# Moving half of the one-hot row work of a PEER gate stage from VectorE to GpSimd

## The chip, the cores and the metric

The kernel runs on one core of a Trainium2 chip. The metric is the time on the device in microseconds (us): the median of three runs of the kernel before is 2217.02 us (2212.64 to 2217.63). What this kernel's measurement can tell from no change is about 0.3%, some 7 us.

## The reference

Two layers, each of a mixer (a short gated convolution beside a chunkwise mLSTM), a memory cross-attention, and a PEER feed-forward block; all in float32, 256 tokens, model width 1024. The change lies in the PEER block:

```python
def block(xb):
    q = (xb @ w_pq).reshape(PEER_BLOCK, P_HEADS, 2, P_HALF)
    sc = jnp.einsum('thpc,hpkc->thpk', q, sub_keys)
    sv, si = lax.top_k(sc, TOPK)
    cand = (sv[..., 0, :, None] + sv[..., 1, None, :]).reshape(PEER_BLOCK, P_HEADS, TOPK * TOPK)
    cid = (si[..., 0, :, None] * N_KEYS + si[..., 1, None, :]).reshape(PEER_BLOCK, P_HEADS, TOPK * TOPK)
    fv, fi = lax.top_k(cand, TOPK)
    eid = jnp.take_along_axis(cid, fi, axis=-1)
    g = jax.nn.softmax(fv.astype(jnp.float32), axis=-1).astype(xb.dtype)
    ue = jnp.take(u_experts, eid, axis=0)
    ve = jnp.take(v_experts, eid, axis=0)
    a = jax.nn.gelu(jnp.einsum('thkd,td->thk', ue, xb), approximate=False)
    return jnp.einsum('thk,thkd->td', g * a, ve)
```

Each token picks, in each of 8 heads, 16 of 128 x 128 = 16384 experts, and weighs them by g. An expert's number is row * 128 + column.

## The kernel before, in words

The kernel gathers nothing. It computes all 16384 experts for all 256 tokens, and multiplies by a gate that is zero where a token has not picked the expert. The gate is an array of 128 rows x 128 columns x 256 tokens, and is made by TensorE out of one-hot vectors: for one token the 128 picks (8 heads x 16) lie along the partitions, hot_row holds for each pick a row of 128 numbers that is g at the pick's row and zero elsewhere, hot_col one that is 1 at the pick's column. Their product over the picks is the token's 128 x 128 gate. g is held in two parts (gate2, a high part and the rest), so hot_row has two parts, and there are two products for each token.

All large products are made in three passes of float32r parts: weights arrive as slabs of 128 x 1024 numbers (512 KB) in a ring of four slots, ScalarE copies a slab to w_hi (L628 in this stage), and VectorE or GpSimd subtracts to get w_lo (L708, L446). For one slab TensorE then makes 24 products (L1087). ScalarE takes the result through Gelu to h_out (L624), and SyncE stores it to DRAM. Later these come back as h_in, GpSimd multiplies them by the gate (L464), and TensorE multiplies them into the output (L1342).

The stage that the change touches is the second half of the first expert product: slabs 64 to 127 of U (HOT_AT = 64). Beside each slab runs one group of four tokens, 64 groups in a layer, 128 in all. The loops are written out by hand on each engine, four groups to a turn (RING = 4), and the order on an engine is the order of the code:

- VectorE, for group n (hot_rows, L1027 to L1041): it waits until the hot_row of the group before is finished; row_is (L1029) compares the numbers 0 to 127 with the rows of four tokens, 128 x 512 elements, in bf16; it waits for gate_mm (the gate products of group n - 1 are made) and for row_is; hot_col (L1036) compares for the columns; hot_row (L1039) multiplies row_is by both parts of g, 128 x 1024 elements. Behind it comes the w_lo of the slab two places ahead (L708).
- TensorE: it waits for hot_col and hot_row, makes the eight gate products of the group (L1325), waits for the slab's w_lo, and makes the slab's 24 products (L1087).
- ScalarE: h_out and w_hi of the slab before, then the copy of the group's gate out of PSUM (L660).
- GpSimd: it took every second w_lo in the first half of the U slabs (POOL_LO), and in this stage it waits at L454 for the last hot_row.

hot_row, hot_col and row_is have one buffer each.

Of the kernel before, what the change touches and what calls it, by code (L numbers as in the profile page):

```python
# [96 lines left out]
EXP_AT = 52  # L97
POOL_LO = (1, 3)
H_SLOTS = 2
TEMPS = 88  # L100
# [27 lines left out]
def trunk(nc, x, mem, slabs, params, sub_keys, out):  # L128
    ctx = ExitStack()
    with ctx:  # L130
# [5 lines left out]
        def at(name, offset, shape, dt=FP32):  # L136
            return nc.alloc_sbuf_tensor_at(name, shape, dt, offset=offset)
# [34 lines left out]
        wif_lo = sb("wif_lo", [P, KB, 8], F32R)  # L172
        row_is = at("row_is", par_at, [P, 4, P], BF16)
        assert top[0] - par_at >= 4 * P * 2
# [85 lines left out]
        def sem(name):  # L260
            return ctx.enter_context(nc.semaphore(name))
# [28 lines left out]
        sc_mm, sc_evac, fin_ready, gexp_ready = sem("sc_mm"), sem("sc_evac"), sem("fin_ready"), sem("gexp_ready")  # L290
        decoded, ret_mm = sem("decoded"), sem("ret_mm")
        y_ready, y_act_ready, y_mm = sem("y_ready"), sem("y_act_ready"), sem("y_mm")
        hot_col_ready, row_is_ready = sem("hot_col_ready"), sem("row_is_ready")
        hot_row_ready = sem("hot_row_ready")
        gate_mm, gate_copied = sem("gate_mm"), sem("gate_copied")
# [90 lines left out]
        def _(pool):  # L386
# [39 lines left out]
            with pool.Fori(0, DEPTH) as layer:  # L426
# [16 lines left out]
                def lo_part(at0, g, j):  # L443

                    pool.wait_ge(hi_ready, layer * SLABS + at0 + g * RING + j + 1)
                    nc.gpsimd.tensor_tensor(w_lo[:, j].rearrange("p k c -> p (k c)"), raw[:, j, :],  # L446
                                            w_hi[:, j].rearrange("p k c -> p (k c)").bitcast(FP32),
                                            ALU.subtract).then_inc(lo_ready[j], 1)

                with pool.Fori(0, HOT_AT // RING - 1) as g:  # L450
                    for j in POOL_LO:
                        lo_part(U_AT + RING, g, j)

                pool.wait_ge(hot_row_ready, (layer + 1) * GROUPS + 1)  # L454
# [13 lines left out]
        def _(act):  # L468
# [66 lines left out]
            with act.Fori(0, DEPTH) as layer:  # L535
# [112 lines left out]
                nc.scalar.activation(g_exp[:], g_exp[:], ACT.Exp).then_inc(gexp_ready, 1)  # L648
                experts(EXP_AT, HOT_AT - RING - EXP_AT)
                for j in range(RING - 1):  # L650
                    gelu_out(HOT_AT - RING, 0, j)

                with act.Fori(0, GROUPS // RING) as g:
                    for s in range(RING):

                        gelu_out(HOT_AT - (0 if s else RING), g, (s - 1) % RING)

                        act.wait_ge(gate_mm, layer * GROUPS + g * RING + s + 2)
                        settle(act)
                        nc.scalar.activation(gate[:, :, ds(g * (4 * RING) + 4 * s, 4)],  # L660
                                             ps[:, 4 + s, :].rearrange("p (t i) -> p i t", t=4),
                                             ACT.Copy).then_inc(gate_copied, 1)
                gelu_out(HOT_AT, U_SLABS // RING - HOT_AT // RING - 1, RING - 1)

# [37 lines left out]
        def _(dve):  # L702
# [72 lines left out]
            with dve.Fori(0, DEPTH) as layer:  # L775
# [240 lines left out]
                dve.wait_ge(ret_mm, layer + 1)  # L1016
                step.mark(nc.vector.tensor_copy(rowT[:], ps[:, 4, 0:T]))
                step.mark(nc.vector.tensor_copy(colT[:], ps[:, 4, T:2 * T]))
# [6 lines left out]
                def hot_rows(n):  # L1025

                    dve.wait_ge(hot_row_ready, layer * GROUPS + n + 1)  # L1027
                    settle(dve)
                    nc.vector.tensor_tensor(row_is[:], iota[:].unsqueeze(1).to_broadcast([P, 4, P]),  # L1029
                                            rowT[:, ds(n * 4, 4)].unsqueeze(2).to_broadcast([P, 4, P]),  # L1030
                                            ALU.is_equal).then_inc(row_is_ready, 1)

                    dve.wait_ge(gate_mm, layer * GROUPS + n + 1)
                    dve.wait_ge(row_is_ready, layer * GROUPS + n + 1)
                    settle(dve)
                    nc.vector.tensor_tensor(hot_col[:], iota[:].unsqueeze(1).to_broadcast([P, 4, P]),  # L1036
                                            colT[:, ds(n * 4, 4)].unsqueeze(2).to_broadcast([P, 4, P]),
                                            ALU.is_equal).then_inc(hot_col_ready, 1)
                    nc.vector.tensor_tensor(hot_row[:], row_is[:].unsqueeze(1).to_broadcast([P, 2, 4, P]),  # L1039
                                            gate2[:, :, ds(n * 4, 4)].bitcast(FP32).unsqueeze(3).to_broadcast([P, 2, 4, P]),  # L1040
                                            ALU.mult).then_inc(hot_row_ready, 1)  # L1041

                with dve.Fori(0, GROUPS // RING) as g:
                    for j in range(RING):
                        hot_rows(g * RING + j)
                        lo_part(layer, U_AT + HOT_AT + (j + 2) // RING * RING, g, (j + 2) % RING)

# [368 lines left out]
```

## Time and profile before

| | |
|---|---|
| median of three runs | 2217.02 us |
| the profiled execution | 2217.02 us, span 2215.4 us |
| TensorE products (PE) | 2147.8 us busy, 97% |
| VectorE (DVE) | 1684.5 us busy, 76% |
| ScalarE (ACT) | 1099.4 us busy, 50% |
| GpSimd (POOL) | 526.5 us busy, 24% |
| row_is, x128 | 0.686 us (median) |
| hot_col, x128 | 0.692 us (median) |
| hot_row, x128 | mean 1.219 us |
| w_lo on VectorE, x620 | mean 1.269 us |
| w_lo on GpSimd, x60 | mean 2.725 us |

PEld is TensorE's loading of weights, which overlaps PE. A busy share over the whole span hides the stages: the touched stage lies from about 501 to 742 us and from about 1600 to 1841 us. Durations in the trace reach from an instruction's start on its engine to its end, and instructions on one engine can overlap by about 0.1 us, so that the distance from start to start is what a busy engine costs. An instruction that stands blocked after its start shows a longer duration.

### The profile page before, as it was taken

What the parts mean: (1) busy time and instruction counts of PE and PEld (TensorE: products, weight loads), DVE (VectorE), ACT (ScalarE), POOL (GpSimd) and SP (SyncE); (2) the same over time, 40 slices, a digit from 0 to 9 for tenths busy, and PEclk for the clock granted to TensorE, in tenths of its full rate; (3) what the DMA queues carried; (4) which work ended last, traced back from release to release, by engine and by line L of the source; (5) the groups of instructions that cost most, each with busy time, mean ns of one, the idle gap of its engine ahead of it and who ended that gap; (6) DMA issues with size and microseconds to landing.
All of it is one profiled execution on the core that took longest, in us unless ns stands there. A gap on an engine that the chain in (4) does not pass through costs nothing. (4 is left out here: it accounts for less than half of the span.)

```text
span 2215.4 us, 46520 instructions
## 1 busy us (share of the span) xinstructions
PE 2147.8 (97%) x14712; PEld 2000.2 (90%) x14712; DVE 1684.5 (76%) x2413; ACT 1099.4 (50%) x1651; POOL 526.5 (24%) x401
## 2 busy tenths in 40 slices
PE   6999999999999899999999999999999998999998
PEld 6999999999999788888789989999999997888886
DVE  6665657999999677777675746689999996776766
ACT  6545544454444455455464545444444444445454
POOL 2110124450000144433330102244300002334432
PEclk9999999999999999999999999999999999999999
DMA  5444556665555677777644454566655556777774
GB/s 191 153 153 152 167 188 228 226 207 181 175 171 175 211 240 241 243 239 241 216 143 133 166 168 160 194 227 220 205 173 173 175 174 218 242 242 239 243 240 164
DMA packets 173976, 437.43 MB, mean 197 GB/s; under 512 B 19360, under 2 KB 84896, under 8 KB 172752
## 3 DMA queue, kind: packets, MB, share of 16 engines
q1 hardware_dynamic: 173232, 432.09, 59.2%
q0 software_dynamic: 672, 4.39, 0.5%
q8 instruction: 44, 0.72, 0.1%
q14 instruction: 28, 0.23, 0.0%
HBM read 399.70 MB, written 36.70 MB: 197 GB/s over the span
## 5 line engine op out<-in xcount | busy, mean ns | idle before, releaser
L708 DVE TENSOR_TENSOR w_lo<-raw,w_hi 128x1024 fp32r<-128x1024 f32 x620 | 785.0, 1269 | 405.2 <-ACT w_hi L676 195.0
L1087 PE MATMUL ps<-act_hi,w_hi 128*128 128x256 f32 x2880 | 827.5, 287 | 10.2 <-DVE w_lo L708 7.0
L1087 PE MATMUL ps<-act_lo,w_hi 128*128 128x256 f32 x2880 | 817.5, 284 | 0.0
L1087 PE MATMUL ps<-act_hi,w_lo 128*128 128x256 f32 x2880 | 817.3, 284 | 0.0
L1087 PEld LDWEIGHTS ps<-act_hi,w_hi 128*128 128x128 f32 x2880 | 555.2, 193 | 12.9 <-issue 5.5
L1087 PEld LDWEIGHTS ps<-act_hi,w_lo 128*128 128x128 f32 x2880 | 555.4, 193 | 0.1
L1087 PEld LDWEIGHTS ps<-act_lo,w_hi 128*128 128x128 f32 x2880 | 554.8, 193 | 0.0
L676 ACT ACTIVATE w_hi<-raw 128x1024 fp32r<-128x1024 f32 x248 | 263.2, 1061 | 338.3 <-PE ps L1342 330.4
L1342 PE MATMUL ps<-w_hi,act_hi 128*128 128x512 f32 x1024 | 400.4, 391 | 13.3 <-DVE act_lo L1053 13.3
L1342 PE MATMUL ps<-w_lo,act_hi 128*128 128x512 f32 x1024 | 400.0, 391 | 0.0
L1342 PE MATMUL ps<-w_hi,act_lo 128*128 128x512 f32 x1024 | 399.6, 390 | 0.0
L464 POOL TENSOR_TENSOR h_in<-h_in,gate 128x256 f32<-128x256 f32 x256 | 271.8, 1062 | 421.5 <-DMA h_in<-h_park 421.5
L624 ACT ACTIVATE h_out<-ps 128x256 f32<-128x256 f32 x256 | 98.5, 385 | 437.1 <-PE ps L1087 423.0
L628 ACT ACTIVATE w_hi<-raw 128x1024 fp32r<-128x1024 f32 x256 | 269.1, 1051 | 0.0
L1342 PEld LDWEIGHTS ps<-w_hi,act_hi 128*128 128x128 f32 x1024 | 193.2, 189 | 54.0 <-DVE act_lo L1053 13.7
L1342 PEld LDWEIGHTS ps<-w_hi,act_lo 128*128 128x128 f32 x1024 | 193.3, 189 | 40.3
L1342 PEld LDWEIGHTS ps<-w_lo,act_hi 128*128 128x128 f32 x1024 | 193.3, 189 | 39.9
L446 POOL TENSOR_TENSOR w_lo<-raw,w_hi 128x1024 fp32r<-128x1024 f32 x60 | 163.5, 2725 | 243.9 <-ACT w_hi L628 243.9
L478 ACT ACTIVATE w_hi<-raw 128x1024 fp32r<-128x1024 f32 x168 | 176.9, 1053 | 62.9 <-PE ps L1087 42.5
L1053 DVE TENSOR_TENSOR act_lo<-h_in,act_hi 128x256 fp32r<-128x256 f32 x256 | 197.5, 772 | 8.0 <-ACT act_hi L668 8.0
L1039 DVE TENSOR_TENSOR hot_row<-row_is,gate 128x1024 fp32r<-128x1024 bf16 x128 | 156.1, 1219 | 0.0
L1325 PE MATMUL ps<-hot_row,hot_col 128*128 128x128 f32 x1024 | 129.8, 269 | 2.0 <-DVE hot_row L1039 2.0
(234 smaller groups left out, 2107.7 us busy)
## 6 DMA issues: line engine op xcount, KB each, us to landing
raw<-slabs SPq DMA_DIRECT2D x684, 512.0 KB, 3.5
h_park<-h_out SPq DMA_DIRECT2D x256, 128.0 KB, 1.7
h_in<-h_park SPq DMA_DIRECT2D x256, 128.0 KB, 3.8
memT<-mem POOLq DMA_DIRECT2D x2, 1024.0 KB, 6.5
skT<-sub_keys POOLq DMA_DIRECT2D x2, 1024.0 KB, 6.8
x_park<-xT SPq DMA_DIRECT2D x2, 1024.0 KB, 5.3
xT<-x_park SPq DMA_DIRECT2D x2, 1024.0 KB, 6.4
xT<-x SPq DMA_DIRECT2D x1, 1024.0 KB, 4.8
```

What stands on the lines that cost most here:

```text
L446: nc.gpsimd.tensor_tensor(w_lo[:, j].rearrange("p k c -> p (k c)"), raw[:, j, :], w_hi[:, j].rearrange("p k c -> p (k c)").bitcast(FP32), ...
L464: nc.gpsimd.tensor_tensor(h_in[:, j:j + 1, :], h_in[:, j:j + 1, :], gate[:, ds(g * RING + j, 1), :], ALU.mult).then_inc(gated_ready, 1)
L478: nc.scalar.activation(w_hi[:, j].rearrange("p k c -> p (k c)"), raw[:, j, :], ACT.Copy).then_inc(hi_ready, 1)
L624: nc.scalar.activation(h_out[:, j % H_SLOTS:j % H_SLOTS + 1, :], ps[:, j:j + 1, 0:T], ACT.Gelu).then_inc(act_evac, 1)
L628: nc.scalar.activation(w_hi[:, j].rearrange("p k c -> p (k c)"), raw[:, j, :], ACT.Copy).then_inc(hi_ready, 1)
L676: nc.scalar.activation(w_hi[:, j].rearrange("p k c -> p (k c)"), raw[:, j, :], ACT.Copy).then_inc(hi_ready, 1)
L708: nc.vector.tensor_tensor(w_lo[:, j].rearrange("p k c -> p (k c)"), raw[:, j, :], w_hi[:, j].rearrange("p k c -> p (k c)").bitcast(FP32), ...
L1039: nc.vector.tensor_tensor(hot_row[:], row_is[:].unsqueeze(1).to_broadcast([P, 2, 4, P]), gate2[:, :, ds(n * 4, 4)].bitcast(FP32).unsqueeze ...
L1053: nc.vector.tensor_tensor(act_lo[:, j:j + 1, :], h_in[:, j:j + 1, :], act_hi[:, j:j + 1, :].bitcast(FP32), ALU.subtract).then_inc(ga_ready, 1)
L1087: last = nc.tensor.matmul(ps[:, j, 0:T], w[:, j, k, :], a[:, k, :], start=(k == 0 and i == 0), stop=(k == KB - 1 and i == 2))
L1325: last = nc.tensor.matmul(ps[:, 4 + s, i * P:(i + 1) * P], hot_col[:, i, :], hot_row[:, part, i, :], start=(part == 0), stop=(part == 1))
L1342: last = nc.tensor.matmul(ps[:, 2 * b + half, :], a[:, j, b * P:(b + 1) * P], w[:, j, 4 * half:4 * half + 4, :].rearrange("p k c -> p (k c)"),
```

## The change

GpSimd gets a loop over the 64 groups. In it, it subtracts the rows of four tokens from the numbers 0 to 127 into row_off (bf16, in the place where row_is was); the difference is zero exactly where row_is was one. In the second group of each four it also makes the w_lo of slot 3, which VectorE leaves out. VectorE makes hot_col as before, waits for row_off, and makes hot_row in two instructions, one for each part of g, each of which compares row_off with zero and multiplies. ScalarE's loop is written from another start; the order of its instructions stays.

```diff
--- before.py
+++ after.py
@@ -96,6 +96,7 @@
 RET_AT = 62
 EXP_AT = 52
 POOL_LO = (1, 3)
+HOT_POOL_LO = 3
 H_SLOTS = 2
 TEMPS = 88
 LO_EVERY = 4.25
@@ -170,7 +171,7 @@
         par = sb("par", [P, N_PARAM])
         wif_hi = sb("wif_hi", [P, KB, 8], F32R)
         wif_lo = sb("wif_lo", [P, KB, 8], F32R)
-        row_is = at("row_is", par_at, [P, 4, P], BF16)
+        row_off = at("row_off", par_at, [P, 4, P], BF16)
         assert top[0] - par_at >= 4 * P * 2
         rowT = sb("rowT", [P, T])
         colT = sb("colT", [P, T])
@@ -288,10 +289,9 @@
         xs_mm, nmax_ready, exp_ready, prob_ready = sem("xs_mm"), sem("nmax_ready"), sem("exp_ready"), sem("prob_ready")
         pt_mm, pt_dve, pt_act, xo_mm = sem("pt_mm"), sem("pt_dve"), sem("pt_act"), sem("xo_mm")
         sc_mm, sc_evac, fin_ready, gexp_ready = sem("sc_mm"), sem("sc_evac"), sem("fin_ready"), sem("gexp_ready")
-        decoded, ret_mm = sem("decoded"), sem("ret_mm")
+        decoded, ret_mm, cols_ready = sem("decoded"), sem("ret_mm"), sem("cols_ready")
         y_ready, y_act_ready, y_mm = sem("y_ready"), sem("y_act_ready"), sem("y_mm")
-        hot_col_ready, row_is_ready = sem("hot_col_ready"), sem("row_is_ready")
-        hot_row_ready = sem("hot_row_ready")
+        hot_col_ready, row_off_ready, hot_row_ready = sem("hot_col_ready"), sem("row_off_ready"), sem("hot_row_ready")
         gate_mm, gate_copied = sem("gate_mm"), sem("gate_copied")
         gated_ready, ga_hi_ready, ga_ready = sem("gated_ready"), sem("ga_hi_ready"), sem("ga_ready")
         settled = sem("settled")
@@ -450,6 +450,20 @@
                 with pool.Fori(0, HOT_AT // RING - 1) as g:
                     for j in POOL_LO:
                         lo_part(U_AT + RING, g, j)
+
+                pool.wait_ge(cols_ready, layer + 1)
+                pool.wait_ge(x_parked, layer * 16 + 16)
+                settle(pool)
+                with pool.Fori(0, GROUPS // RING) as g:
+                    for j in range(RING):
+
+                        pool.wait_ge(hot_row_ready, layer * GROUPS + g * RING + j + 1)
+                        settle(pool)
+                        nc.gpsimd.tensor_tensor(row_off[:], iota[:].unsqueeze(1).to_broadcast([P, 4, P]),
+                                                rowT[:, ds(g * (4 * RING) + 4 * j, 4)].unsqueeze(2).to_broadcast([P, 4, P]),
+                                                ALU.subtract).then_inc(row_off_ready, 1)
+                        if j == 1:
+                            lo_part(U_AT + HOT_AT, g, HOT_POOL_LO)
 
                 pool.wait_ge(hot_row_ready, (layer + 1) * GROUPS + 1)
                 settle(pool)
@@ -646,21 +660,17 @@
                 experts(RING, EXP_AT - RING)
                 act.wait_ge(fin_ready, layer + 1)
                 nc.scalar.activation(g_exp[:], g_exp[:], ACT.Exp).then_inc(gexp_ready, 1)
-                experts(EXP_AT, HOT_AT - RING - EXP_AT)
-                for j in range(RING - 1):
-                    gelu_out(HOT_AT - RING, 0, j)
+                experts(EXP_AT, HOT_AT - EXP_AT)
 
                 with act.Fori(0, GROUPS // RING) as g:
                     for s in range(RING):
-
-                        gelu_out(HOT_AT - (0 if s else RING), g, (s - 1) % RING)
 
                         act.wait_ge(gate_mm, layer * GROUPS + g * RING + s + 2)
                         settle(act)
                         nc.scalar.activation(gate[:, :, ds(g * (4 * RING) + 4 * s, 4)],
                                              ps[:, 4 + s, :].rearrange("p (t i) -> p i t", t=4),
                                              ACT.Copy).then_inc(gate_copied, 1)
-                gelu_out(HOT_AT, U_SLABS // RING - HOT_AT // RING - 1, RING - 1)
+                        gelu_out(HOT_AT, g, s)
 
                 def gated_hi(g, j):
 
@@ -1014,7 +1024,7 @@
                 while due[0] < HOT_AT:
                     next_lo()
                 dve.wait_ge(ret_mm, layer + 1)
-                step.mark(nc.vector.tensor_copy(rowT[:], ps[:, 4, 0:T]))
+                nc.vector.tensor_copy(rowT[:], ps[:, 4, 0:T]).then_inc(cols_ready, 1)
                 step.mark(nc.vector.tensor_copy(colT[:], ps[:, 4, T:2 * T]))
                 step.link(nc.vector.tensor_copy(gate2[:, 0], ps[:, 5, 0:T]))
                 step.link(nc.vector.tensor_tensor(gate2[:, 1], ps[:, 5, 0:T], gate2[:, 0].bitcast(FP32), ALU.subtract))
@@ -1024,26 +1034,25 @@
 
                 def hot_rows(n):
 
-                    dve.wait_ge(hot_row_ready, layer * GROUPS + n + 1)
-                    settle(dve)
-                    nc.vector.tensor_tensor(row_is[:], iota[:].unsqueeze(1).to_broadcast([P, 4, P]),
-                                            rowT[:, ds(n * 4, 4)].unsqueeze(2).to_broadcast([P, 4, P]),
-                                            ALU.is_equal).then_inc(row_is_ready, 1)
-
                     dve.wait_ge(gate_mm, layer * GROUPS + n + 1)
-                    dve.wait_ge(row_is_ready, layer * GROUPS + n + 1)
                     settle(dve)
                     nc.vector.tensor_tensor(hot_col[:], iota[:].unsqueeze(1).to_broadcast([P, 4, P]),
                                             colT[:, ds(n * 4, 4)].unsqueeze(2).to_broadcast([P, 4, P]),
                                             ALU.is_equal).then_inc(hot_col_ready, 1)
-                    nc.vector.tensor_tensor(hot_row[:], row_is[:].unsqueeze(1).to_broadcast([P, 2, 4, P]),
-                                            gate2[:, :, ds(n * 4, 4)].bitcast(FP32).unsqueeze(3).to_broadcast([P, 2, 4, P]),
-                                            ALU.mult).then_inc(hot_row_ready, 1)
+                    dve.wait_ge(row_off_ready, layer * GROUPS + n + 1)
+                    settle(dve)
+                    for part in range(2):
+                        last = nc.vector.scalar_tensor_tensor(
+                            hot_row[:, part], row_off[:], 0.0,
+                            gate2[:, part, ds(n * 4, 4)].bitcast(FP32).unsqueeze(2).to_broadcast([P, 4, P]),
+                            ALU.is_equal, ALU.mult)
+                    last.then_inc(hot_row_ready, 1)
 
                 with dve.Fori(0, GROUPS // RING) as g:
                     for j in range(RING):
                         hot_rows(g * RING + j)
-                        lo_part(layer, U_AT + HOT_AT + (j + 2) // RING * RING, g, (j + 2) % RING)
+                        if (j + 2) % RING != HOT_POOL_LO:
+                            lo_part(layer, U_AT + HOT_AT + (j + 2) // RING * RING, g, (j + 2) % RING)
 
                 for j in (2, 3):
                     lo_part(layer, V_AT, 0, j)
```

GpSimd's stage in the program after, one turn of the loop (L457 to L472 of the changed kernel); before, nothing stood between L450 and L454:

```order
L462 ISA [waits hot_row_ready]
L462 TENSOR_TENSOR row_off<-iota,rowT 128x512
L460 REGISTER_ALU
L462 ISA [waits hot_row_ready]
L462 TENSOR_TENSOR row_off<-iota,rowT 128x512
L445 ISA
L446 TENSOR_TENSOR w_lo<-raw,w_hi 128x1024 [waits hi_ready]
L460 REGISTER_ALU
L462 ISA [waits hot_row_ready]
L462 TENSOR_TENSOR row_off<-iota,rowT 128x512
```

The four row_off of a turn are each behind a wait for the hot_row of the group before, and the w_lo of slot 3 stands between the second and the third.

VectorE before, one group and the w_lo behind it, the second of a turn:

```order
L1027 ISA
L1029 ISA [waits hot_row_ready]
L1029 TENSOR_TENSOR row_is<-iota,rowT 128x512
L1036 REGISTER_ALU [waits gate_mm,row_is_ready]
L1036 TENSOR_TENSOR hot_col<-iota,colT 128x512
L1039 REGISTER_ALU
L1039 TENSOR_TENSOR hot_row<-row_is,gate_72 128x1024
L707 REGISTER_ALU
L708 TENSOR_TENSOR w_lo<-raw,w_hi 128x1024 [waits hi_ready]
```

VectorE after, the same group and the start of the next:

```order
L1037 ISA
L1039 ISA [waits gate_mm]
L1039 TENSOR_TENSOR hot_col<-iota,colT 128x512
L1045 REGISTER_ALU [waits row_off_ready]
L1045 SCALAR_TENSOR_TENSOR hot_row<-row_off,gate_72 128x512
L1045 ISA
L1045 SCALAR_TENSOR_TENSOR hot_row<-row_off,gate_72 128x512
L1037 ISA
L1039 ISA [waits gate_mm]
L1039 TENSOR_TENSOR hot_col<-iota,colT 128x512
```

row_is has gone to GpSimd, hot_row is two instructions of 512 elements that wait for GpSimd, and no w_lo stands behind this group; behind the other three of a turn it still does.

## Rows read from the trace of the kernel before

**Rows 1.** Busy time of each engine in two stretches; the second is the touched stage:
```profile
core 0: us, PE busy (x) PEld busy (x) DVE busy (x) ACT busy (x) POOL busy (x), PEclk, DMA share, GB/s
360.00:400.00 40.00, 40.00 (x336) 40.00 (x335) 34.81 (x138) 18.36 (x28) 16.84 (x7) 1.00 0.71 226
640.00:680.00 40.00, 40.00 (x342) 40.00 (x341) 37.74 (x44) 19.73 (x33) 0.00 (x0) 1.00 0.52 167
```
**Rows 2.** Waits of PE, 420 to 760 us: in total, times, longest:
```profile
PE ps L1087 <- DVE w_lo L708: 3.4, 2, 1.7
PE ps L1325 <- DVE hot_row L1039: 1.0, 1, 1.0
```
**Rows 3.** Chain of waits in the stage: start, us, what:
```profile
1650.57 0.85 PE ps L1325 x8
1651.42 2.92 PE ps L1087 x24
```
**Rows 4.** Timeline of DVE, one period: start, us, engine, line, operation:
```profile
1649.04 1.22 DVE L1039 TENSOR_TENSOR hot_row<-row_is,gate 128x1024 fp32r<-128x1024 bf16 x1
1650.17 1.22 DVE L708 TENSOR_TENSOR w_lo<-raw,w_hi 128x1024 fp32r<-128x1024 f32 x1
1651.31 0.69 DVE L1029 TENSOR_TENSOR row_is<-iota,rowT 128x512 bf16<-128x512 f32 x1
1652.20 0.69 DVE L1036 TENSOR_TENSOR hot_col<-iota,colT 128x512 fp32r<-128x512 f32 x1 [0.21 <-DVE row_is L1029]
1652.81 1.22 DVE L1039 TENSOR_TENSOR hot_row<-row_is,gate 128x1024 fp32r<-128x1024 bf16 x1
```
**Rows 5.** Timeline of PE at the same place:
```profile
1654.09 0.97 PEld L1325 LDWEIGHTS ps<-hot_row,hot_col 128*128 128x128 f32 x8
1654.18 1.02 PE L1325 MATMUL ps<-hot_row,hot_col 128*128 128x128 f32 x8
```
**Rows 6.** Timeline of DVE, eight scalar_tensor_tensor alone, and beside GpSimd:
```profile
29.02 3.26 DVE L751 SCALAR_TENSOR_TENSOR xn<-xT,par,rstd_pre 128x256 f32<-128x256 f32 x8
57.68 5.30 DVE L751 SCALAR_TENSOR_TENSOR xn<-memT,par,rstd 128x256 f32<-128x256 f32 x8
```
**Rows 7.** Timelines of POOL and DVE in the routing of tokens:
```profile
453.29 4.14 POOL L446 TENSOR_TENSOR w_lo<-raw,w_hi 128x1024 fp32r<-128x1024 f32 x1 [1.41 <-ACT w_hi L628]
459.05 2.79 POOL L446 TENSOR_TENSOR w_lo<-raw,w_hi 128x1024 fp32r<-128x1024 f32 x1 [1.62 <-ACT w_hi L628]
...
452.88 2.28 DVE L993 TENSOR_TENSOR pick<-a_f,iota 128x2048 f32<-128x2048 f32 x1
455.19 4.38 DVE L1000 TENSOR_TENSOR pick<-pick,top_i 128x2048 f32<-128x2048 f32 x1
459.50 3.42 DVE L708 TENSOR_TENSOR w_lo<-raw,w_hi 128x1024 fp32r<-128x1024 f32 x1
```
**Rows 8.** Timelines of POOL and DVE in the expert output stage:
```profile
760.97 1.20 POOL L464 TENSOR_TENSOR h_in<-h_in,gate 128x256 f32<-128x256 f32 x1 [0.85 <-DMA h_in<-h_park]
...
760.34 1.23 DVE L708 TENSOR_TENSOR w_lo<-raw,w_hi 128x1024 fp32r<-128x1024 f32 x1
761.48 0.97 DVE L1053 TENSOR_TENSOR act_lo<-h_in,act_hi 128x256 fp32r<-128x256 f32 x1
```
**Rows 9.** Timelines of POOL and DVE, an input read by broadcast:
```profile
1572.48 2.39 POOL L446 TENSOR_TENSOR w_lo<-raw,w_hi 128x1024 fp32r<-128x1024 f32 x1 [0.96 <-ACT w_hi L628]
...
1572.53 4.49 DVE L993 TENSOR_TENSOR pick<-b_f,iota 128x2048 f32<-128x2048 f32 x1
```
**Rows 10.** Timeline of POOL, unblocked instructions of 1024 and 512 elements:
```profile
441.77 2.41 POOL L446 TENSOR_TENSOR w_lo<-raw,w_hi 128x1024 fp32r<-128x1024 f32 x1 [3.35 <-ACT w_hi L628]
...
21.98 1.30 POOL L415 TENSOR_TENSOR sq<-sq 128x512 f32<-128x512 f32 x1
```
**Rows 11.** Timelines at the end of the second stage, last hot_row and POOL's load:
```profile
1837.58 1.22 DVE L1039 TENSOR_TENSOR hot_row<-row_is,gate 128x1024 fp32r<-128x1024 bf16 x1
...
1839.54 0.60 POOL L456 DMA_DIRECT2D par<-params  x1 [247.57 <-DVE hot_row L1039]
```
**Rows 12.** Timeline of DVE at the start of the first stage:
```profile
500.72 0.69 DVE L1029 TENSOR_TENSOR row_is<-iota,rowT 128x512 bf16<-128x512 f32 x1
501.62 0.69 DVE L1036 TENSOR_TENSOR hot_col<-iota,colT 128x512 fp32r<-128x512 f32 x1 [0.21 <-issue]
```

## The prediction

> **What bounds the kernel now.** I read the busy shares of stretches first, then TensorE's waits, then the chain of waits, then the timeline of one period in the stage that the change touches. In this stage, the 64 "hot" groups of each layer, TensorE counts as busy for all 40 us of a stretch and VectorE for 37.7 [rows 1]. Over the whole of the first layer's stage TensorE waits only 1.0 us for hot_row, once, at the start [rows 2]. The chain runs through TensorE alone: 0.85 us for the eight gate products of a group and 2.92 us for the 24 products of a slab, 3.77 us together [rows 3]. But VectorE has no room either. Its starts in one period are hot_row, then w_lo 1.13 us later, row_is 1.14 later, hot_col 0.89 later (0.21 of it idle, for its own semaphore), and the next hot_row 0.61 later: 3.77 us as well [rows 4]. The hot_row that begins at 1652.81 ends at 1654.03 and TensorE loads hot_col at 1654.09 [rows 4, 5]. So VectorE sets the pace and TensorE runs just behind it. TensorE's own floor is near: where no gates are made it does 336 products in 40 us, 0.119 each [rows 1], so a group needs 0.85 + 24 x 0.119 = 3.71. At most 0.06 us a group, 128 x 0.06 = 8 us in all, can be won by relieving VectorE. GpSimd is idle in this stage, 0.00 us busy [rows 1].
>
> **The change part by part.** VectorE loses row_is in every group (0.60 and the idle 0.29 behind it) and one w_lo in four. It keeps hot_col. Its one hot_row of 1024 elements becomes two scalar_tensor_tensor of 512. GpSimd gains one row_off of 512 elements a group and one w_lo of 1024 in four groups. ScalarE's order of work stays the same but for being written in another loop, so it is priced at nothing.
>
> Price of the two new VectorE instructions: eight scalar_tensor_tensor of 256 elements take 3.26 us, 0.41 each or a little less from start to start [rows 6]. Starts behind w_lo (1024) and hot_col (512) lie 1.14 and 0.61 apart, 0.53 for 512 elements more [rows 4], so 256 more elements are 0.27, and one of 512 is about 0.67; two are 1.33. The bounds are 0.61 each, as hot_col, and 1.14, as the 1024 elements of w_lo. If nothing else mattered, VectorE would need per block of four groups 4 x (0.61 + 1.33) + 3 x 1.14 = 11.2 us, against 15.08 now.
>
> But something else matters: in this trace VectorE and GpSimd do not work side by side on such operands. The pick that starts at 455.19 takes 4.38 us instead of 2.28, and ends 2.14 after GpSimd's w_lo does (457.43). The w_lo of VectorE at 459.50 takes 3.42 and ends 1.08 after GpSimd's (461.84). GpSimd's own w_lo issued at 453.29 during a pick ends 2.27 after that pick (455.16) [rows 7]. In the expert output stage it is the same with small tiles: GpSimd's h_in ends 0.60 after VectorE's w_lo, and then act_lo ends 0.28 after h_in [rows 8]. An input read by broadcast does not escape: pick<-b_f,iota took 4.49 us behind a GpSimd instruction that began 0.05 earlier [rows 9]. Nor does scalar_tensor_tensor: eight of them took 5.30 instead of 3.26 while GpSimd scaled zT [rows 6]. The one waiting gets its turn after one instruction of the other [rows 7, 8]. Thus I add up the work of both engines.
>
> The Trainium skill says the same as a rule (SBUF — State Buffer, Who interferes with whom): a VectorE instruction with two SBUF inputs and a GpSimd instruction that reads SBUF exclude each other for the whole instruction. By it all of hot_col, hot_row and w_lo are held, and a rival in which only the plain w_lo is held drops out; the trace agrees, with the 4.49 us above.
>
> Prices under exclusion, between 256 and 1024 elements by the element: row_off ends 0.60 + 1.67/3 = 1.16 after VectorE lets go (alone it would take 1.30, as a 512-element add did [rows 10]); GpSimd's w_lo 2.27; hot_col ends 0.28 + 0.27 = 0.55 after GpSimd lets go. No row shows GpSimd reading one value 128 times over or writing bf16: the bounds are the 0.60 of 256 elements and the 2.27 of 1024.
>
> Now a period, from the end of hot_row. GpSimd's next row_off waits for that end, because row_off is a single buffer. VectorE's w_lo is already running (1.14). Behind it GpSimd has asked, and VectorE's hot_col has not: it waits for gate_mm, which comes 1.17 after hot_row (1655.20 against 1654.03 [rows 4, 5]). So row_off goes first (1.16), then hot_col (0.55), then the two halves of hot_row (1.33): 4.18 us. This holds for groups 0, 1 and 3 of each block. In group 1 GpSimd puts its w_lo between hot_col and hot_row, since nothing holds it back once row_off is done, and ScalarE's w_hi for that slot is finished before: 2.27 more, less 0.06 for the restart, 6.39. Group 2 has no w_lo ahead: GpSimd starts on the semaphore. How late is bounded by 0 and by the 0.74 from the last hot_row's end (1838.80) to the par load [rows 11]; I take 0.24, since that load has a loop's end and its own issue in it. Then 0.24 + 1.30 + 0.55 + 1.34 = 3.43. TensorE, at 3.71 a group, is late there by 0.3 and has caught up in the next.
>
> Sum: 4.18 + 6.39 + 3.43 + 4.18 = 18.18 us a block against 15.08, 3.10 more; 32 blocks give +99.2 us. At the start of each layer's stage row_is no longer stands in front of the first hot_col (0.90, 500.72 to 501.62 [rows 12]) while the two halves cost 0.19 more than hot_row: -0.7 twice, -1.4, within the 1.0 that TensorE waits there [rows 2]. The profiled execution took 2217.02 us (span 2215.4), which is also the median. 2217.0 + 99.2 - 1.4 = 2314.8, so 2315 us.
>
> A second rule would speak against the change. The Trainium skill (Vector Engine (DVE) Microarchitecture Reference, Points that are easy to get wrong) says that a scalar_tensor_tensor with two SBUF sources that aren't bf16 runs at half rate. Here one source, row_off, is bf16 and the other isn't; and the trace disagrees for the plain case, with 0.41 us for 256 elements from two f32 sources, where half rate would need 0.53 for the elements alone. By the rule, were it to hold here, each half would cost 0.53 more; that is rival 4, worked out from the row.
>
> **Rivals.**
> 1. The engines do work side by side here. For it: GpSimd's w_lo took its plain 2.41 in a stretch of VectorE's searches [rows 10]. Against it: rows 6 to 9. Then VectorE's 11.2 us a block and the chain hot_row, row_off, hot_row (0.24 + 1.30 + 1.33 = 2.9) fit under TensorE's 3.71: 2217.0 - 8 - 1.4 = 2208 us. This is the other side; it decides as soon as the exclusive sum of a block falls under 15.08.
> 2. Each of the five turns of GpSimd in a block costs about 0.25 more than the sum has: VectorE's restart on a semaphore, as the 0.21 behind row_is [rows 4], or hot_col getting ahead of row_off, so that hot_row then stands waiting. 5 x 0.25 x 32 = +40: 2355 us.
> 3. row_off is priced off the mark: as 256 elements, -0.56 x 128 = -72, 2243 us; as 1024, +1.11 x 128 = +142, 2457 us.
> 4. Half rate for the two new VectorE instructions: +0.53 x 8 x 32 = +136, 2451 us.
> (That TensorE's clock falls in the new pauses is no case of its own: the longest would be about 2.7 us, and the granted clock is 1.00 in the stretches of this stage [rows 1].)
>
> **How the numbers follow.** Forecast 0.59, with its own range 2290 to 2335; rival 2 0.22; rival 3 0.05 on the cheap side and 0.05 on the dear; rival 4 0.03; rival 1 0.06. The range 2275 to 2370 takes in the forecast and rival 2, and leaves out 0.19. This kernel can tell 0.3% (7 us) from nothing. Rival 1 lies just beyond that: 0.04 faster and 0.02 the same. All else is slower: 0.94.
>
> **What would show it.** In the changed profile TensorE should wait for hot_row about 18.18 - 14.84 = 3.3 us a block, over 100 us in total, most of it in one group of four. GpSimd's row_off should last 1.3 to 2.5 us by when it asks, its w_lo 2.3 to 3; the first half of hot_row in group 1 should show 2.5 us or more, and hot_col over 1 us in most groups. A block should repeat every 18.2 us. Row_off at 1.3, hot_col at 0.69 and a block at 14.9 would prove the sum of both engines wrong. A row_off that ends more than 1.3 after VectorE's w_lo would move the price of that term alone.

## The result: 64 us slower, where 98 were forecast

The changed kernel takes 2281.44 us (median of four runs, 2279.03 to 2285.06); the kernel before took 2217.32 beside it. The ratio is 1.0293, with a 95% interval of 1.0273 to 1.0315. The forecast was 2315 us with a range of 2275 to 2370. The direction came as forecast, and so did what causes the loss, VectorE and GpSimd holding each other up. The loss was a third smaller, 64 us in place of 98, and it arises in one group of four, where the prediction had some of it in the others too.

The profiled execution has a span of 2279.5 us, 64.1 more than before. The first view is again the busy time by stretch, in the same columns as [rows 1]: the stretch from 640 us, one from 650 inside it, the five microseconds from 662, and one microsecond of those.

```profile
640.00:680.00 40.00, 35.69 (x285) 35.08 (x284) 30.56 (x34) 17.39 (x29) 21.59 (x12) 0.96 0.47 150
650.00:660.00 10.00, 10.00 (x87) 10.00 (x86) 8.46 (x10) 4.50 (x8) 5.81 (x4) 1.00 0.56 174
662.00:667.00 5.00, 5.00 (x31) 5.00 (x32) 3.03 (x4) 0.60 (x1) 2.42 (x2) 0.66 0.38 131
663.00:664.00 1.00, 1.00 (x7) 1.00 (x7) 0.53 (x1) 0.57 (x1) 0.08 (x1) 0.50 0.99 311
```

TensorE now makes 285 products in 40 us, where it made 342, and VectorE is *less* busy too, 30.56 against 37.74: both wait. GpSimd works 21.59 us where it did nothing. From 662 to 667 us the granted clock is 0.66 on average, and from 663 to 664 it is 0.50.

TensorE's waits in the first layer, in the columns of [rows 2]:

```profile
PE ps L1334 <- DVE hot_row L1045: 25.1, 17, 1.9
PE ps L1096 <- DVE w_lo L718: 3.4, 2, 1.7
```

17 waits for 64 groups, 16 blocks of four: TensorE is late once in every four groups, by about 1.5 us, and once more at the start. The timelines of VectorE and GpSimd show which; they cover one block, that is one turn of the loops, four groups. The two halves of hot_row often stand in one row, "x2", from the first's start to the second's end:

```profile
641.44 3.48 DVE L1045 SCALAR_TENSOR_TENSOR hot_row<-row_off,gate 128x512 fp32r<-128x512 bf16 x2
646.33 0.69 DVE L1039 TENSOR_TENSOR hot_col<-iota,colT 128x512 fp32r<-128x512 f32 x1 [1.41 <-PE ps L1334]
646.94 1.29 DVE L1045 SCALAR_TENSOR_TENSOR hot_row<-row_off,gate 128x512 fp32r<-128x512 bf16 x2
648.14 1.22 DVE L718 TENSOR_TENSOR w_lo<-raw,w_hi 128x1024 fp32r<-128x1024 f32 x1
...
654.51 1.28 DVE L1045 SCALAR_TENSOR_TENSOR hot_row<-row_off,gate 128x512 fp32r<-128x512 bf16 x2
655.72 1.21 DVE L718 TENSOR_TENSOR w_lo<-raw,w_hi 128x1024 fp32r<-128x1024 f32 x1
657.65 0.73 DVE L1039 TENSOR_TENSOR hot_col<-iota,colT 128x512 fp32r<-128x512 f32 x1 [0.72 <-PE ps L1334]
658.30 3.48 DVE L1045 SCALAR_TENSOR_TENSOR hot_row<-row_off,gate 128x512 fp32r<-128x512 bf16 x2
...
641.14 2.63 POOL L446 TENSOR_TENSOR w_lo<-raw,w_hi 128x1024 fp32r<-128x1024 f32 x1 [0.17 <-ACT w_hi L642]
645.18 1.04 POOL L462 TENSOR_TENSOR row_off<-iota,rowT 128x512 bf16<-128x512 f32 x1 [1.41 <-DVE hot_row L1045]
656.05 1.78 POOL L462 TENSOR_TENSOR row_off<-iota,rowT 128x512 bf16<-128x512 f32 x1 [2.01 <-DVE hot_row L1045]
```

The hot_row at 641.44 takes 3.48 us instead of 1.28, since GpSimd's w_lo, issued at 641.14, holds it until 643.77. Its end at 644.92 releases TensorE. From 641.44 to the next such row at 658.30 a block takes 16.86 us, before 4 x 3.77 = 15.08. From end to end of hot_row the four groups take 5.99, 3.31, 3.78 and 3.78. TensorE's gate products start at 644.98, 648.85, 652.62 and 656.39, steps of 3.87, 3.77 and 3.77: behind the group that is held, the other three are not late.

Two stages have 30 full blocks from end to end of hot_row and twice three groups more (13.07 against 11.31): 30 x 1.78 + 2 x 1.76 = 57 us. The rest of the 64 is the clock. Four blocks take 18.35 to 18.40 us, and the last three groups of the second stage take 14.57 where others take 13.07. In these five the granted clock fell. TensorE's rows in one of them, from the gate products on (of a slab's 24 products four are shown):

```profile
661.84 1.39 PE L1334 MATMUL ps<-hot_row,hot_col 128*128 128x128 f32 x8 [1.51 <-DVE hot_row L1045]
663.35 0.41 PE L1096 MATMUL ps<-act_hi,w_lo 128*128 128x256 f32 x1
663.56 0.41 PE L1096 MATMUL ps<-act_lo,w_hi 128*128 128x256 f32 x1
663.77 0.41 PE L1096 MATMUL ps<-act_hi,w_hi 128*128 128x256 f32 x1
665.69 0.38 PE L1096 MATMUL ps<-act_hi,w_hi 128*128 128x256 f32 x1
```

Behind a pause of 1.51 us the products come every 0.21 us instead of every 0.12: the granted clock is at its lower level, 1.2 of 2.4 GHz, and a slab costs 1.5 us more. Five times 1.5 is 7.5 us. 57 + 7.5 = 64.5, and that is also what the trace has: from the end of the first hot_row of a stage to the end of the last, the two stages take 269.07 and 270.52 us, before 237.56 and 237.55.

### The profile page after: what moved, and what is told of

The parts are those of the page before. It is cut to its first block, busy times and chain, and to the rows that moved or that the text cites. A ratio compares the mean times of both kernels' runs of the same rounds, so it can differ in the third digit from the quotient of the medians.

```text
span 2279.5 us, 47074 instructions
## 1 busy us (share of the span) xinstructions
PE 2162.0 (95%) x14712; PEld 2007.9 (88%) x14712; DVE 1640.9 (72%) x2381; ACT 1104.3 (48%) x1653; POOL 807.3 (35%) x561
## 4 chain that ended last, share of the span: by engine, by line
PE 84%; DVE 10%; issue 4%; ACT 1%; POOL 1%; DMA 1%; DVEq 1%; POOLq 0%; ACTq 0%; SPq 0%; another core or an unknown queue 0%
PE ps L1096 42%; PE ps L1351 31%; PE ps L1334 5%; DVE hot_row L1045 5%; DVE w_lo L718 2%; PE ps L1256 2%; PE ps L1309 1%; PE ps L1246 1%; PE ps L1281 1%; DVE xn L761 1%; DVE pick L1003 0%; DVE hot_col L1039 0%; POOL sq L415 0%; ACT w_hi L492 0%; PE ps L1153 0%
## 5 line engine op out<-in xcount | busy, mean ns | idle before, releaser
L718 DVE TENSOR_TENSOR w_lo<-raw,w_hi 128x1024 fp32r<-128x1024 f32 x588 | 742.1, 1265 | 416.3 <-ACT w_hi L686 208.2
L478 POOL TENSOR_TENSOR h_in<-h_in,gate 128x256 f32<-128x256 f32 x256 | 261.3, 1021 | 434.1 <-DMA h_in<-h_park 434.1
L446 POOL TENSOR_TENSOR w_lo<-raw,w_hi 128x1024 fp32r<-128x1024 f32 x92 | 251.4, 2733 | 245.3 <-ACT w_hi L642 245.3
L462 POOL TENSOR_TENSOR row_off<-iota,rowT 128x512 bf16<-128x512 f32 x128 | 202.5, 1582 | 257.8 <-DVE hot_row L1045 252.9
L1045 DVE SCALAR_TENSOR_TENSOR hot_row<-row_off,gate 128x512 fp32r<-128x512 bf16 x256 | 234.5, 955 | 0.0
L1062 DVE TENSOR_TENSOR act_lo<-h_in,act_hi 128x256 fp32r<-128x256 f32 x256 | 188.7, 737 | 7.9 <-ACT act_hi L678 7.9
```

The source lines that it names most:

```text
L462: nc.gpsimd.tensor_tensor(row_off[:], iota[:].unsqueeze(1).to_broadcast([P, 4, P]), rowT[:, ds(g * (4 * RING) + 4 * j, 4)].unsqueeze(2).to ...
L478: nc.gpsimd.tensor_tensor(h_in[:, j:j + 1, :], h_in[:, j:j + 1, :], gate[:, ds(g * RING + j, 1), :], ALU.mult).then_inc(gated_ready, 1)
L718: nc.vector.tensor_tensor(w_lo[:, j].rearrange("p k c -> p (k c)"), raw[:, j, :], w_hi[:, j].rearrange("p k c -> p (k c)").bitcast(FP32), ...
L1045: last = nc.vector.scalar_tensor_tensor(hot_row[:, part], row_off[:], 0.0, gate2[:, part, ds(n * 4, 4)].bitcast(FP32).unsqueeze(2).to_broa ...
L1062: nc.vector.tensor_tensor(act_lo[:, j:j + 1, :], h_in[:, j:j + 1, :], act_hi[:, j:j + 1, :].bitcast(FP32), ALU.subtract).then_inc(ga_ready, 1)
```

## The experiments

All were timed beside the kernel before, which took 2217.63 us in the first four and 2217.43 in the last two.

### The w_lo of slot 3 back on VectorE

```diff
-                        if j == 1:
-                            lo_part(U_AT + HOT_AT, g, HOT_POOL_LO)
...
-                        if (j + 2) % RING != HOT_POOL_LO:
-                            lo_part(layer, U_AT + HOT_AT + (j + 2) // RING * RING, g, (j + 2) % RING)
+                        lo_part(layer, U_AT + HOT_AT + (j + 2) // RING * RING, g, (j + 2) % RING)
```

> The changed kernel with the w_lo of slot 3 back on VectorE; row_off stays on GpSimd, hot_row in two halves. Theory A (the exclusive sum, with the prices that the changed kernel showed: w_lo 1.14, row_off 0.91, hot_col 0.54, two halves 1.20, so 3.79 us a group, beside 3.77 for TensorE): every group takes 3.78 to 3.79, a block of four 15.1 to 15.2, and the time is 2217 to 2220 us, as before the change. No clock drop in the stage, since TensorE has no long pause. Rival B (the handshake with GpSimd is what costs, in each group): at least half of the 64 us stays, 2250 us or more.

Measured: 2218.13 us, ratio 1.0006 (0.9992 to 1.0020). Every block takes 15.15 us. Timelines of VectorE and GpSimd:

```profile
643.28 1.21 DVE L716 TENSOR_TENSOR w_lo<-raw,w_hi 128x1024 fp32r<-128x1024 f32 x1
644.76 1.18 DVE L1037 TENSOR_TENSOR hot_col<-iota,colT 128x512 fp32r<-128x512 f32 x1 [0.27 <-PE ps L1331]
645.86 1.28 DVE L1043 SCALAR_TENSOR_TENSOR hot_row<-row_off,gate 128x512 fp32r<-128x512 bf16 x2
647.06 1.21 DVE L716 TENSOR_TENSOR w_lo<-raw,w_hi 128x1024 fp32r<-128x1024 f32 x1
...
643.61 1.78 POOL L462 TENSOR_TENSOR row_off<-iota,rowT 128x512 bf16<-128x512 f32 x1 [2.01 <-DVE hot_row L1043]
```

Here one reads the exclusive sum directly, the sum of both engines' times when only one of them works at a time. w_lo ends at 644.49; GpSimd, which asked at 643.61, ends at 645.39, 0.90 later; hot_col, which asked at 644.76, ends at 645.94, 0.55 later; the halves end at 647.14, 1.20 later; and the next w_lo has begun at 647.06: 3.78 from start to start. Moving row_is to GpSimd thus gives VectorE nothing: it lost 0.89 (row_is and the idle time behind it) and stands 0.90 for row_off. Theory A held and rival B fell: the handshake in each group costs 0.07 us a block at most (15.15 against 15.08), which the time cannot show, and the loss belongs to the w_lo.

### Only the w_lo of slot 3 on GpSimd, in the kernel before

```diff
+                with pool.Fori(0, GROUPS // RING) as g:
+                    pool.wait_ge(row_is_ready, layer * GROUPS + g * RING + 2)
+                    settle(pool)
+                    lo_part(U_AT + HOT_AT, g, 3)
...
                         hot_rows(g * RING + j)
-                        lo_part(layer, U_AT + HOT_AT + (j + 2) // RING * RING, g, (j + 2) % RING)
+                        if j != 1:
+                            lo_part(layer, U_AT + HOT_AT + (j + 2) // RING * RING, g, (j + 2) % RING)
```

> The kernel before, with one thing done alone: the w_lo of slot 3 is made by GpSimd, once row_is of the second group is made; row_is and the one hot_row stay on VectorE. Theory A: GpSimd's w_lo holds VectorE for 2.2 to 2.3 us in one group of four and VectorE saves only 1.14 for it in the next, where TensorE (3.77 a group) has no use for it: a block of about 16.6 against 15.08, 2260 to 2270 us. Rival C (only the difference of 1.13 us counts, as VectorE makes good the rest): 2253 us. Rival B (the w_lo is not the cost, the handshake is): 2217 to 2225 us.

Measured: 2283.76 us, ratio 1.0299 (1.0277 to 1.0322). The w_lo alone brings the whole loss:

```profile
643.61 0.69 DVE L1041 TENSOR_TENSOR hot_col<-iota,colT 128x512 fp32r<-128x512 f32 x1 [0.21 <-DVE row_is L1034]
644.22 3.42 DVE L1044 TENSOR_TENSOR hot_row<-row_is,gate 128x1024 fp32r<-128x1024 bf16 x1
647.89 0.69 DVE L1034 TENSOR_TENSOR row_is<-iota,rowT 128x512 bf16<-128x512 f32 x1 [0.24 <-DVE hot_row L1044]
649.06 0.69 DVE L1041 TENSOR_TENSOR hot_col<-iota,colT 128x512 fp32r<-128x512 f32 x1 [0.48 <-PE ps L1331]
...
644.13 2.44 POOL L446 TENSOR_TENSOR w_lo<-raw,w_hi 128x1024 fp32r<-128x1024 f32 x1 [14.33 <-ACT w_hi L633]
```

The single hot_row stands for GpSimd, 3.42 us instead of 1.22. A block takes 16.76 us, 5.97 + 3.24 + 3.77 + 3.78. In the group behind, VectorE is spared a w_lo of 1.14 us but ends only 0.53 earlier (3.24 against 3.77): row_is starts 0.24 us after hot_row's end, and hot_col then stands 0.48 us for TensorE's gate products, where it stood 0.21 before. What a held engine loses in one group, it gets back in the next only as far as TensorE lets it. The expectation had a block of 16.6 and 2260 to 2270 us; the time is above that range by 14 us. The clock makes up most of it: seven falls lie in the two stages of this execution, some 10 us at 1.5 each. The block, longer by 0.16 us than expected, makes up 5 more.

### TensorE's own period

```diff
-                    dve.wait_ge(hot_row_ready, layer * GROUPS + n + 1)
-                    settle(dve)
-                    nc.vector.tensor_tensor(row_is[:], iota[:].unsqueeze(1).to_broadcast([P, 4, P]),
-                                            rowT[:, ds(n * 4, 4)].unsqueeze(2).to_broadcast([P, 4, P]),
-                                            ALU.is_equal).then_inc(row_is_ready, 1)
                     dve.wait_ge(gate_mm, layer * GROUPS + n + 1)
-                    dve.wait_ge(row_is_ready, layer * GROUPS + n + 1)
...
+                nc.vector.tensor_tensor(row_is[:], iota[:].unsqueeze(1).to_broadcast([P, 4, P]),
+                                        rowT[:, 0:4].unsqueeze(2).to_broadcast([P, 4, P]),
+                                        ALU.is_equal).then_inc(row_is_ready, 1)
+                dve.wait_ge(row_is_ready, layer + 1)
+                settle(dve)
                 with dve.Fori(0, GROUPS // RING) as g:
```

> The kernel before without row_is in the groups: it is made once for each stage, so all groups use the rows of the first four tokens (this part of the computation is left out). VectorE has 0.89 us less in each group, so TensorE's own period shows. Theory A (TensorE itself needs 3.77 us a group): the group stays at 3.77 and the time at 2215 to 2218 us. Rival D (my sum in the prediction, 3.71 us a group): 8 us less, 2208 to 2210 us.

Measured: 2217.18 us, ratio 1.0006 (0.9994 to 1.0019). VectorE now has spare time in each group, and it shows as a wait for TensorE:

```profile
641.91 0.69 DVE L1029 TENSOR_TENSOR hot_col<-iota,colT 128x512 fp32r<-128x512 f32 x1 [0.82 <-PE ps L1324]
642.52 1.22 DVE L1032 TENSOR_TENSOR hot_row<-row_is,gate 128x1024 fp32r<-128x1024 bf16 x1
643.65 1.22 DVE L708 TENSOR_TENSOR w_lo<-raw,w_hi 128x1024 fp32r<-128x1024 f32 x1
645.68 0.69 DVE L1029 TENSOR_TENSOR hot_col<-iota,colT 128x512 fp32r<-128x512 f32 x1 [0.81 <-PE ps L1324]
```

The group stays at 3.77 (641.91 to 645.68), though VectorE idles 0.8 us in it. So TensorE itself needs 3.77 us, not the 3.71 that I had put together from two stages; rival D fell. In this stage relief of VectorE wins nothing, since both engines happened to need the same 3.77 us.

### A GpSimd instruction that only writes

```diff
                         if j == 1:
-                            lo_part(U_AT + HOT_AT, g, HOT_POOL_LO)
+                            pool.wait_ge(hi_ready, layer * SLABS + U_AT + HOT_AT + g * RING + HOT_POOL_LO + 1)
+                            settle(pool)
+                            nc.gpsimd.memset(w_lo[:, HOT_POOL_LO].rearrange("p k c -> p (k c)").bitcast(FP32),
+                                             0.0).then_inc(lo_ready[HOT_POOL_LO], 1)
```

> The changed kernel with GpSimd's w_lo replaced by a memset of the same 1024 elements, which writes and reads nothing (the low part of the slab in slot 3 is left out and is zero). Theory A with reads as the thing that excludes (two SBUF inputs on VectorE against a GpSimd instruction that reads): the memset runs beside hot_row, the first half of hot_row shows 0.7 us, groups are 3.78 throughout, 2217 to 2221 us. Rival E (any GpSimd instruction excludes): hot_row is held for the memset's length, some 1 us or more in one group of four, 2235 to 2280 us.

Measured: 2218.20 us, ratio 1.0001 (0.9987 to 1.0014).

```profile
641.40 0.73 DVE L1042 TENSOR_TENSOR hot_col<-iota,colT 128x512 fp32r<-128x512 f32 x1 [0.72 <-PE ps L1337]
642.06 1.28 DVE L1048 SCALAR_TENSOR_TENSOR hot_row<-row_off,gate 128x512 fp32r<-128x512 bf16 x2
...
641.83 0.95 POOL L468 MEMSET w_lo<- 128x1024 f32 x1 [0.24 <-ACT w_hi L645]
```

The memset runs from 641.83 to 642.78, across the end of hot_col and the start of hot_row, and both halves take their 1.28 us. Theory A held: the same place in the program, the same 1024 elements written, and no wait. So it is not by writing that GpSimd's w_lo holds hot_row. What is left is its reading, though the memset is also another operation and shorter, 0.95 us against 2.44 for the subtraction in e2_only_lo. By the Trainium skill (SBUF — State Buffer, Who interferes with whom) a VectorE instruction with two SBUF inputs contends with a GpSimd one that reads SBUF and not with one that only writes it; this run agrees, 1.28 us beside a writer against 3.48 beside a reader.

### Prices of single instructions

Each of the four groups of a turn has its own row_off, and groups 2 and 3 read the zero of hot_row from eps, a [P,1] tile with one value for each partition, in place of an immediate, a number that stands in the instruction. In the code, iota repeated is the numbers 0 to 127, row is the value read 128 times over, and dense is gate2 read as 512 separate numbers. Group 0 keeps its row_off:

```diff
+                        if j == 1:
+                            nc.gpsimd.tensor_tensor(row_off[:], dense, dense, ALU.subtract).then_inc(row_off_ready, 1)
+                        if j == 2:
+                            nc.gpsimd.tensor_tensor(row_off[:], iota[:].unsqueeze(1).to_broadcast([P, 4, P]), dense,
+                                                    ALU.subtract).then_inc(row_off_ready, 1)
+                        if j == 3:
+                            nc.gpsimd.tensor_tensor(row_off[:], dense, row, ALU.subtract).then_inc(row_off_ready, 1)
...
-                        hot_rows(g * RING + j)
+                        hot_rows(g * RING + j, 0.0 if j < 2 else eps[:, 0:1])
```

> Made from e1_lo_back, to price single instructions; the gates are left wrong by it in three groups of four. GpSimd's row_off is made in four ways, one for each group of a turn: as in the changed kernel (numbers 0 to 127 repeated, and a row value read 128 times over); from two dense inputs; from the repeated numbers and a dense input; from a dense input and the value read 128 times over. VectorE's halves of hot_row take their zero as an immediate in groups 0 and 1, and from a [P,1] tile in groups 2 and 3. Theory A (the broadcast inputs are what made row_off 0.26 us cheaper than the plain 512-element 1.30): as is 1.78 from issue to end behind w_lo, dense and dense 2.04, the mixed ones between. Rival F (the bf16 output makes it cheaper): 1.78 for all four. For the halves: 0.67 from start to start with the tile, as the rows that the prediction took its price from have such a tile, against 0.60 with the immediate; rival: 0.60 for both.

Measured, in one execution (2240.99 us): GpSimd's and VectorE's timelines.

```profile
644.79 1.78 POOL L465 TENSOR_TENSOR row_off<-iota,rowT 128x512 bf16<-128x512 f32 x1 [2.13 <-DVE hot_row L1052]
648.51 1.85 POOL L468 TENSOR_TENSOR row_off<-gate 128x512 bf16<-128x512 f32 x1 [1.94 <-DVE hot_row L1052]
652.29 2.12 POOL L470 TENSOR_TENSOR row_off<-iota,gate 128x512 bf16<-128x512 f32 x1 [1.94 <-DVE hot_row L1052]
656.54 1.77 POOL L473 TENSOR_TENSOR row_off<-gate,rowT 128x512 bf16<-128x512 f32 x1 [2.13 <-DVE hot_row L1052]
...
643.13 1.40 DVE L1052 SCALAR_TENSOR_TENSOR hot_row<-row_off,eps,gate 128x512 fp32r<-128x512 bf16 x2
644.46 1.21 DVE L725 TENSOR_TENSOR w_lo<-raw,w_hi 128x1024 fp32r<-128x1024 f32 x1
645.94 1.18 DVE L1046 TENSOR_TENSOR hot_col<-iota,colT 128x512 fp32r<-128x512 f32 x1 [0.27 <-PE ps L1340]
647.04 1.28 DVE L1052 SCALAR_TENSOR_TENSOR hot_row<-row_off,gate 128x512 fp32r<-128x512 bf16 x2
648.25 1.22 DVE L725 TENSOR_TENSOR w_lo<-raw,w_hi 128x1024 fp32r<-128x1024 f32 x1
652.03 1.21 DVE L725 TENSOR_TENSOR w_lo<-raw,w_hi 128x1024 fp32r<-128x1024 f32 x1
656.21 1.21 DVE L725 TENSOR_TENSOR w_lo<-raw,w_hi 128x1024 fp32r<-128x1024 f32 x1
```

With the tile two halves and the start of w_lo lie 1.33 us apart (643.13 to 644.46), with the immediate 1.21 (647.04 to 648.25): 0.67 and 0.60 each, as expected. row_off has to be read from the end of the w_lo that holds it, not by its duration, as it is issued at different times: the first ends 0.90 after (646.57 against 645.67), the one of iota and gate 1.17 after (654.41; w_lo from 652.03 to 653.24). The other two come to 0.89, by the same reading. So neither theory has it whole. A bf16 output does not suffice to make it cheap, since the dear one writes bf16 too. Beside iota, the row value read 128 times over is worth 0.27 us against a dense input. But the form of two dense inputs was cheap as well; in it both inputs were the same array, and I can't say whether two different dense arrays would be. The f32 add of 512 elements that the prediction leaned on had two different inputs and took 1.30 us unblocked [rows 10], where row_off takes 1.04. A blocked row_off is counted at 0.90, 0.14 less; the same 0.14 off the add gives an estimate of 1.16, about what iota and gate cost here.

### GpSimd's w_lo in three pieces

```diff
-                        if j == 1:
-                            lo_part(U_AT + HOT_AT, g, HOT_POOL_LO)
+                            pool.wait_ge(hi_ready, layer * SLABS + U_AT + HOT_AT + g * RING + HOT_POOL_LO + 1)
+                            settle(pool)
+                        if j:
+                            piece = slice((0, 0, 3, 6)[j], (0, 3, 6, 8)[j])
+                            ins = nc.gpsimd.tensor_tensor(w_lo[:, HOT_POOL_LO, piece], raw[:, HOT_POOL_LO].rearrange("p (k c) -> p k c", k=KB)[:, piece],
+                                                          w_hi[:, HOT_POOL_LO, piece].bitcast(FP32), ALU.subtract)
+                            if j == RING - 1:
+                                ins.then_inc(lo_ready[HOT_POOL_LO], 1)
```

> The changed kernel with GpSimd's w_lo of slot 3 in three pieces, 384, 384 and 256 elements, behind the row_off of groups 1, 2 and 3. Theory A (every GpSimd read instruction holds VectorE for its length, wherever it stands, and VectorE has nothing to spare): groups of 3.79, 4.67, 4.1 and 4.4, a block of 16.9, with no pause of TensorE over 1 us and so without clock drops in the stage: 2270 to 2278 us. Rival G (short pieces fit into the time in which VectorE waits for the gate products, 0.7 us in each group): a block of 15.5 or less, 2235 us or less.

Measured: 2268.31 us, ratio 1.0233 (1.0203 to 1.0264), 2 us under the expected range. All blocks take 16.75 us, 4.61 + 4.02 + 4.33 + 3.79. Each piece holds an instruction of VectorE, so rival G fell: the first and the third hold hot_row, 2.10 and 1.83 us instead of 1.28, and the second holds hot_col, 1.41 instead of 0.69. No block is longer than the others, and the granted clock is 1.00 in the stretches of the first stage. The rows are a stretch from its middle, TensorE's waits in the first layer, and VectorE's three held instructions:

```profile
640.00:680.00 40.00, 37.65 (x307) 36.23 (x306) 33.86 (x35) 18.85 (x30) 24.95 (x18) 1.00 0.52 169
PE ps L1341 <- DVE hot_row L1052: 14.6, 33, 0.6
...
642.23 2.10 DVE L1052 SCALAR_TENSOR_TENSOR hot_row<-row_off,gate 128x512 fp32r<-128x512 bf16 x2
645.73 1.41 DVE L1046 TENSOR_TENSOR hot_col<-iota,colT 128x512 fp32r<-128x512 f32 x1 [1.41 <-PE ps L1341]
650.86 1.83 DVE L1052 SCALAR_TENSOR_TENSOR hot_row<-row_off,gate 128x512 fp32r<-128x512 bf16 x2
```

TensorE waits for hot_row about twice in a block, 0.6 us at most, where it waited 1.5 us in the changed kernel. The block is 0.11 us shorter than in the changed kernel, worth 3.5 us, and the five falls of the clock are gone, worth 7.5; together 11 of the 13 us that lie between the two times.

## Why the prediction came out as it did

**What held.** VectorE and GpSimd exclude each other on these operands, by whole instructions: e1_lo_back shows the sum, and e4_write_only shows that a GpSimd instruction that only writes does not exclude hot_row. The place was right too: GpSimd's w_lo goes between hot_col and hot_row of the second group of four and holds hot_row there. With the measured prices the four groups of my schedule become 3.78, 5.99, 3.31 and 3.78, and these are what the trace has.

**The steps that failed**, by size:

- *The price of row_off*, 1.16 us after VectorE lets go, was 0.90. It was taken by the element from rows with two different dense inputs [rows 7, 8]. Four a block: 1.04 us, 33 us in all. That it might be cheaper stood in the bounds (0.60) and in rival 3, but far too rare and too far off.
- *The price of a half of hot_row*, 0.67 us, was 0.60. The rows it came from [rows 6] read their scalar from a tile, the new instruction has an immediate, and that is 0.06 to 0.07 us (e5_prices). Eight a block: 0.5 us, 17 us in all. The lower bound, 0.61 as hot_col, was the right value.
- *TensorE's floor*, 3.71 us, was 3.77. I joined 0.85 from one stage to 24 x 0.119 from another. This is not in the sum of the forecast, but it decides rival 1. Had the engines worked side by side, the kernel would have been at 2217, the same, and not at 2208: e3_floor frees VectorE of 0.89 us a group and stays at 2217.18.
- *The wait that took over in group 2.* With the two cheaper prices my 3.43 us would be 3.04. It was 3.31, since hot_col then waits for TensorE's gate products (1.41 us in the trace) and no longer for row_off: 0.27 x 32, 9 us the other way.
- *The clock* I had set aside in a bracket. The reason given was a granted clock of 1.00 [rows 1], read in a stage without pauses. The pauses were 1.5 us and not 2.7, and the clock still fell behind five of them, 7.5 us. Like the step before, it went against the first two, and brought the sum nearer to the time than its prices deserved.

Together: 98 - 33 - 17 + 9 + 7.5 = 64.5, against 64 measured. That 2281 lies inside 2275 to 2370 is in part luck. The forecast's own range began at 2290, no rival had 2281, and with the two prices put right and nothing else the sum would have been 2265, outside. The two effects that it did not have brought the time back in.

**Signs that I had named.** A block of 18.2 us was 16.86. TensorE's wait for hot_row was to be 3.3 us a block and over 100 us in total; it was 1.5 a block and 25.1 us in the first stage. At the forecast prices groups 0, 1 and 3 were to take 4.18 us or more, too long for TensorE; at the real ones groups 0 and 3 take 3.78, and there hot_row is ready when TensorE gets to it. The first half of hot_row in the second group was to show 2.5 us or more: 3.48 for both, 2.9 for the first. hot_col was to show over 1 us in most groups, and showed 0.72: it came late itself, released by the gate products only when GpSimd was nearly done. In e1_lo_back, where TensorE runs closer behind, it shows 1.18. Rival 4 fell: two halves took 1.28 us, no half rate. Rival 2 fell: in e1_lo_back, with four turns of GpSimd a block, a turn costs nothing beyond its length.

## What to carry to other kernels

An idle engine is not free help: before moving elementwise work from VectorE to GpSimd, look in the trace for a row of VectorE that takes longer while GpSimd reads, and if there is one, add both engines' times. A 1024-element subtraction that takes VectorE 1.14 us held it for 2.2 us when GpSimd made it, which is worse than making it oneself. And test first whether relief can pay at all: leave the work out, as in e3_floor; if the time stays, relief pays nothing there, as here, where TensorE had the same period. A price is best taken from a row with the same kinds of operands (immediate or tile, broadcast or dense), not only the same size.

## What the runs showed of the hardware that I had not expected

- A GpSimd memset of 1024 elements beside hot_row held nothing up, while GpSimd's subtraction at the same place held it for 2.2 us (e4_write_only: 1.28 us for both halves, against 3.48).
- A pause of TensorE of 1.5 us once in 17 us was followed by a fall of the granted clock to its lower level five times in 32 blocks, not each time, and one of 1.4 us seven times in 32 (e2_only_lo); pauses of at most 0.6 us, two in each block (e6_pieces), were followed by none. Why those blocks and not others stays open.
- A [P,1] tile in place of an immediate costs a scalar_tensor_tensor 0.06 us (e5_prices: 1.33 us for two against 1.21).
- A 512-element GpSimd subtraction costs 0.90 us behind VectorE if one input is a value read over and over, and 1.17 if it reads the numbers 0 to 127 and a dense array (e5_prices).
